# Identity products on TensorE in the waits between stages of a two-block layer kernel

### What does this kernel compute?

```python
def hybrid_layer(x, ...):                      # second block; the first has the same shape of stages
    h = rms_norm(x, ffn1_pre_g)
    x = x + 0.5 * rms_norm(swiglu(h, ffn1_w_gate, ffn1_w_up, ffn1_w_down), ffn1_post_g)
    h = rms_norm(x, mix_pre_g)
    proj = h @ w_in
    q, k, v, z, xbc, dt = jnp.split(proj, IN_SPLITS, axis=-1)
...
    attn = diff_attention(q, k, v, lam, attn_subln_g, lambda_init).astype(x.dtype)
    ssm = ssd_mixer(z, xbc, dt, conv_w, conv_b, dt_bias, a_log, d_skip, ssm_norm_g)
    mixed = jnp.concatenate([attn, ssm], axis=-1) @ w_out
    x = x + rms_norm(mixed, mix_post_g)
    h = rms_norm(x, ffn2_pre_g)
    x = x + 0.5 * rms_norm(swiglu(h, ffn2_w_gate, ffn2_w_up, ffn2_w_down), ffn2_post_g)
    return x
```

### What does the change do?

`keep_turning(out, n)` issues n products of the 128x128 identity with itself, in f32, into a bank that is free. `turn_ahead(stage, n)` claims the second transpose bank of a stage and does so there. Ten calls are put in, with 5, 7, 8, 17, 13, 10, 40, 34, 22 and 32 products. Nothing reads their results; the banks are overwritten later by products or transposes that start anew. The call for ssm stands behind PE's wait for `ssm_y`, the scaled state-space output, and ahead of the transposes of it; the one for mg stands ahead of the transposes that wait for `merged`.

```diff
--- before.py
+++ after.py
@@ -686,6 +686,16 @@
                         last = pe.transpose(t_bank(stage, j)[:, P * q:P * q + P], s, ident[:, :])
                     last.then_inc(t_done, 1)
 
+            def keep_turning(out, n):
+
+                for _ in range(n):
+                    pe.matmul(out[:, 0:P], ident[:, :], ident[:, :], start=True, stop=True)
+
+            def turn_ahead(stage, n):
+
+                t_claim(pe, stage, 1)
+                keep_turning(t_bank(stage, 1), n)
+
             def tiles(src, n):
 
                 return [src[:, tt, P * k:P * k + P] for k in range(n) for tt in range(NT)]
@@ -884,18 +894,22 @@
 
             pa, pb = [[f"{n}{i}" for i in range(4)] for n in ("pa", "pb")]
             claim_all(pa)
+            keep_turning(bank("pa3"), 5)
             new_stream("ya")
             wide_panel(pa, S_WA, range(4))
             pe.wait_ge(yb_ready, 1)
             transposes("yb", tiles(SU, 4))
             claim_all(pb)
+            keep_turning(bank("pb3"), 7)
             new_stream("yb")
             wide_panel(pb, S_WB, range(4, 8), order=BY_HALF)
+            turn_ahead("mg", 8)
             transposes("mg", tiles(XN, NK), waits=lambda j: (merged, 2 + j // 2 * 2))
             new_stream("mg")
             by_token(["ho0", "ho1"], S_WO)
             by_token(["ho2", "ho3"], S_WO + 4)
 
+            turn_ahead("n2", 17)
             transposes("n2", tiles(XN, NK), norm=1)
             new_stream("n2")
             for h in range(PEER_H + 1):
@@ -935,6 +949,7 @@
                 hidden(S_EXP + n, n % 2)
 
 
+            turn_ahead("idx", 13)
             pe.wait_ge(sel_ready, 1)
             transposes("idx", [s[:, tt, :] for s in (I1S, I2S, GS) for tt in range(NT)])
 
@@ -968,6 +983,8 @@
             with pe.Fori(1, BESIDE // FOUR, 1) as i:
                 for s in range(FOUR):
                     beside(i * FOUR + s, s)
+            claim(pe, "ex3")
+            keep_turning(bank("ex3"), 10)
             pe.wait_ge(gate_out, T // ONES)
             pe.wait_ge(gate_mul, T // ONES)
             pe.wait_ge(beside_done, BESIDE)
@@ -1047,11 +1064,13 @@
                 chunk(NF - 2, 0)
                 down(NF - 1, s0 + 3 * NF - 1, s0 + 3 * NF, 1, stop=True)
 
+            turn_ahead("ffa", 40)
             transposes("ffa", tiles(XN2, NK), norm=2)
             new_stream("ffa")
             feed_forward(S_FFA, 0, [f"fa{i}" for i in range(4)])
 
 
+            turn_ahead("mix", 34)
             transposes("mix", tiles(XN2, NK), norm=3)
             new_stream("mix")
             pe.wait_ge(small_split, 2)
@@ -1161,9 +1180,11 @@
             names = [f"wm{i}" for i in range(4)]
             raw_panel(names, [RAW2, RAW2 + 1], [MIXA[:, k] for k in range(4)])
             pe.wait_ge(ssm_y, 1)
+            turn_ahead("ssm", 22)
             transposes("ssm", tiles(XS, NK))
             new_stream("ssm")
             wide_panel(names, S_WM, range(NK), start=False)
+            turn_ahead("ffb", 32)
             transposes("ffb", tiles(XN2, NK), norm=4)
             new_stream("ffb")
             feed_forward(S_FFB, NF, [f"fb{i}" for i in range(4)])
```

### What did one profiled run look like?

One profiled execution on the slowest core, in us unless ns is written; L12 is line 12 of the kernel. 1 busy time (PEld: TensorE's weight loads), 2 busy tenths in 40 slices (PEclk: granted clock), 3 DMA queues, 4 the chain that ended last, 5 costly groups with the idle time before them and its releaser, 6 DMA issues.

```text
span 1693.5 us, 25978 instructions
## 1 busy us (share of the span) xinstructions
PE 1589.4 (94%) x9080; PEld 1372.1 (81%) x9080; DVE 1220.1 (72%) x2048; ACT 796.2 (47%) x1212; POOL 129.0 (8%) x75
## 2 busy tenths in 40 slices
PE   6989889999999999999999999799987989879997
PEld 5778778889998888888888888688877967568886
DVE  4575559979998777677777777677777585367776
ACT  4544355447775434334444444544445553254443
POOL 1000157810000000000000000000001200000000
PEclk9999889999999999999999999899998989889999
DMA  5434434542324555455555555455552322345552
GB/s 199 174 133 165 135 120 170 174 150 101 124 99 159 191 195 198 173 176 196 183 188 197 177 195 204 147 177 196 181 191 83 130 75 100 124 140 195 183 189 99
DMA packets 38953, 270.42 MB, mean 160 GB/s; under 512 B 4705, under 2 KB 5217, under 8 KB 6642
## 3 DMA queue, kind: packets, MB, share of 16 engines
q1 hardware_dynamic: 37296, 266.97, 45.3%
q10 hardware_dynamic: 1602, 2.71, 0.5%
HBM read 268.62 MB, written 1.05 MB: 159 GB/s over the span
## 4 chain that ended last, share of the span: by engine, by line
PE 88%; DVE 7%; ACT 3%; issue 1%; DMA 1%; DVEq 0%; SPq 0%; ACTq 0%
PE ps L697 55%; PE ps L732 17%; PE ps L734 7%; PE ps L944 3%; PE ps L686 1%; DVE wlo L526 1%; PE ps L731 1%; PE ps L803 1%; DMA raw<-in_panels 1%; ACT arena L1221 1%; ACT whi L505 1%; PE ps L1093 1%; DVE XT L1675 0%; DVE arena L2151 0%; PE ps L911 0%
## 5 line engine op out<-in xcount | busy, mean ns | idle before, releaser
L732 PE MATMUL ps<-XT,whi 128*128 128x512 f32 x1200 | 431.5, 400 | 1.9 <-DVE wlo L526 1.9
L697 PE MATMUL ps<-XT,whi 128*128 128x256 f32 x1696 | 315.3, 302 | 5.0 <-DVE wlo L526 5.0
L734 PE MATMUL ps<-XT,wlo 128*128 128x256 f32 x1050 | 296.1, 282 | 0.0
L505 ACT ACTIVATE whi<-raw 128x1024 fp32r<-128x1024 f32 x178 | 187.2, 1057 | 226.3 <-PE ps L697 165.1
L526 DVE TENSOR_TENSOR wlo<-raw,whi 128x1024 fp32r<-128x1024 f32 x156 | 196.0, 1267 | 128.8 <-ACT whi L505 127.3
L697 PE MATMUL ps<-whi,HAh 128*128 128x512 f32 x688 | 269.9, 392 | 5.2 <-DVE HAl L1947 3.0
L697 PEld LDWEIGHTS ps<-XT,whi 128*128 128x128 f32 x1696 | 267.7, 196 | 5.4 <-issue 5.3
L697 PE MATMUL ps<-wlo,HAh 128*128 128x512 f32 x688 | 268.6, 390 | 0.0
L697 PE MATMUL ps<-whi,HAl 128*128 128x512 f32 x688 | 268.3, 390 | 0.0
L732 PEld LDWEIGHTS ps<-XT,whi 128*128 128x128 f32 x1200 | 224.1, 190 | 47.3 <-DVE wlo L526 2.2
L734 PEld LDWEIGHTS ps<-XT,wlo 128*128 128x128 f32 x1050 | 199.9, 190 | 5.9
(11 more groups left out here) (267 smaller groups left out, 2110.4 us busy)
## 6 DMA issues: line engine op xcount, KB each, us to landing
raw<-in_experts SPq DMA_DIRECT2D x128, 1024.0 KB, 4.8
raw<-in_panels SPq DMA_DIRECT2D x58, 1024.0 KB, 4.8
raw<-in_ffa SPq DMA_DIRECT2D x33, 1024.0 KB, 4.8
raw<-in_ffb SPq DMA_DIRECT2D x33, 1024.0 KB, 4.8
arena<-in_row_post ACTq DMA_DIRECT2D x3, 512.0 KB, 3.8
X<-in_x SPq DMA_DIRECT2D x2, 512.0 KB, 5.3
out<-X SPq DMA_DIRECT2D x2, 512.0 KB, 2.7
arena<-in_row_ln ACTq DMA_DIRECT2D x2, 256.0 KB, 8.0
```

The costliest lines, as they stand in the source:

```text
L505: act.activation(whi[:, buf(p), :], half(item_of(p), p % 2), ACT.Copy).then_inc(part_hi, 1)
L697: last = pe.matmul(out, x if w_moving else w, w if w_moving else x, start=start and n == 0, stop=stop and n == 2)
L732: last = pe.matmul(out, wh[:, k], XT[:, k], start=k == 0, stop=k == NK - 1)
L734: pe.matmul(out[:, T:], wl[:, k], XTh[:, k], start=False, stop=False)
```

### How fast was the old version?

| | |
|---|---|
| median of 3 runs | 1690.93 us (1690.29 to 1694.8) |
| the profiled execution, its own time | 1695.54 us |
| its span in the trace | 1693.5 us |
| PE busy | 1589.4 us (94%) |
| DVE, ACT, POOL busy | 72%, 47%, 8% |
| share of the chain that ended last: PE, DVE, ACT | 88%, 7%, 3% |
| mean granted clock of PE | 0.968 |

### What happened to the run time?

About level: a run takes 0.23% less time than it did.

| | |
|---|---|
| the changed kernel, median of 20 runs | 1688.72 us (1686.04 to 1692.42) |
| the kernel before, median of 20 runs | 1693.58 us (1689.48 to 1695.53) |
| ratio, changed to before | 0.9977, 95% interval 0.9968 to 0.9986 |
| the profiled execution of the changed kernel, its own time and its span | 1688.65 us, 1686.8 us |
| mean granted clock in the profiled executions, before and changed | 0.968, 0.986 |

The change gains 0.23%: 3.9 us by the ratio, 4.9 us by the medians, against the 9.4 us between the forecast of 1681.5 us and the time it started from. The measured time lies 0.7 us above the top of the stated range.

What follows compares the result with a forecast made beforehand. DVE and ACT bound the kernel while PE idles, half-clock PE right behind each wait; 1690.9 us minus 14.4 saved behind the waits plus 4.9 for ssm gave 1681.4, predicted as 1681.5 us, range 1677 to 1688.

Steps and rivals of the forecast that it cites:

- ssm: Transposes of the scaled state-space output: PE had no idle time there, so the 22 products lie on the path, adding 4.9 us.
- mg: Stage whose transposes wait for `merged`: DVE or ACT soon bind again, so its filling gains only 1.0 us.
- the long waits stay: At all filled waits: the waits remain and only slow work behind them goes; 40 products take 9.0 of ffa's 9.44 us.
- way to a slower kernel: Identity products fail to hold the clock: long fillings overrun by about 14 us, time near 1710 us; slower by over 0.3%: 0.05.
- the 14.4 us that the other fillings were to save: Sum of forecast gains from slow work removed behind the waits in yb, mg, n2, idx, experts' output, ffa, mix and ffb.
- yb: Stage with transposes at 168.88 us before the change: PE alone binds, so its filling gains 1.7 us.
- n2: Stage with a 4.56 us wait, filled by 17 products: gains about 2.3 us out of the table's 3.8.
- ffb: Stage with a 7.80 us wait, filled by 32 products: gains the same 2.1 us as ffa.
- idx: Stage ahead of the gate products: DVE or ACT soon bind again, so its filling gains only 0.8 us.
- ffa: First feed-forward stage, 9.44 us wait: 1.1 us saved from transposes to first product, 1.0 us in products behind, 2.1 together.
- mix: Stage with an 8.11 us wait, filled by 34 products: gains 3.0 us because its slow stretch is longer.
- the experts' output: Stage at 535.31 us before the change: PE alone binds, so its filling gains 1.4 us.

### Why was the prediction wrong?

**The main cause.** The change gains only 3.9 us of 1693 because one of its ten fillings gives back more than half of what the others bring. The 22 identity products placed behind the wait for the state-space output run when their input has long been finished (1436.92 us), and push the transposes from 1450.84 to 1455.76 us. With these products taken out the kernel took 1683.80 us against 1692.47 before, ratio 0.9953 against 0.9977 with them. The other nine save 8.0 us, by holding TensorE's clock at 1.00 in some of the places where it had been 0.50.

**Right: the direction, the long waits stay, and ssm.** The prediction said that the fillings end before the waits do: the 40 products of the first feed-forward stage took 9.09 us where the wait had been 9.44, and 0.51 us of idleness were left. It priced a product at 0.224 us; these took 0.227. It said that the ssm products add 4.9 us: 4.9 measured. Its way to a slower kernel, that identity products don't hold the clock, did not happen in the fillings themselves (its own terms give an overrun of about 13 us for that, where it said 14).

**The step that failed: the 14.4 us that the other fillings were to save.** The prediction priced the slow work behind the waits that would go at 14.4 us, from one execution, and took it as gained in every one. With the ssm products taken out, so that only these fillings are left, the kernel saved 8.0 us (4.7 to 11.0 by the interval of the ratio). In the pair of traces of before and changed kernel these stages gained 9.0 us; mg fell short of its term by 1.1 us, yb and n2 by 1.0 each, ffb and idx by 0.7, ffa and mix by 0.5. The gain of 0.23% also lies in the band, within 0.3%, that the prediction had given a chance of 0.15.

**Wrong: "ffa gains 2.1, ffb the same, mix 3.0", "n2 about 2.3".** In the pair of traces they gained 1.6, 1.4, 2.5 and 1.3. One part is a size: from first transpose to first product 0.7 us were saved in each of the three long stages ffa, mix and ffb, not the 1.1 taken from ssm. There the eight transposes follow each other; here, at full clock, the first two are done before the second half of the norm is, and the third starts 0.58 us behind the first, 0.16 us of it idle. The other part is a mechanism that the prediction missed: it took a clock that is full at the end of the filling to be full until the products. Among the transposes PE has little to do (0.61 us busy in 2 us of the first feed-forward stage), and behind that the clock fell in some executions although the wait was filled; in n2 it was at 0.50 in 222 to 224 us, behind a wait that was filled. With the three long fillings alone, two traces of the same kernel showed 0.50 behind ffa's filling both times and behind ffb's once; ffa then gained 0.2 to 0.3 us, and the kernel 1.5 to 2.0 us by its ratios instead of 5.2. With six more products in the 1.5 us pause among the transposes of each of the three stages the clock stayed at 1.00 in all of them in the one trace taken, and the median went from 1690.69 to 1687.09 us. That the pause is what lets the clock fall is supported by this and not settled: with the pause left empty ffa held in three traces of five and ffb in two.

**Wrong: "In yb and the experts' output PE alone binds: 1.7 and 1.4".** The slow stretches were real in the one trace that was read, but they come and go. With the three long fillings alone, so with no filling in yb or ahead of the experts' output, one execution ran both at 1.00 and another both at 0.50, with spans of 1684.9 and 1690.0 us. A filling there can gain only in the executions that have the fall. The experts' output gave 1.5 us in the pair of traces, close to the 1.4 forecast, but that is luck of the pair: the kernel without a filling there shows the same 1.5 us in one of its two executions. In yb the filling also costs every time: it stands behind a bank that is read only after 1.35 us of idleness, so that it begins at 171.17 and ends at 172.97 us, while the first product could have started at 171.84 and did at 172.73, 0.9 us later. Of the 1.7 us forecast 0.7 were left, in a pair of executions where the fall was indeed saved.

**Wrong, small: mg and idx.** Forecast 1.0 and 0.8, measured a loss of 0.1 and a gain of 0.1. In mg the clock fell to 0.50 behind the first transposes all the same, later than before; in the kernel with the 22 products moved ahead of the attention output's wait it did not fall there, and mg gained 1.5 us. In idx PE had gained 1.5 us by the gate products, but then stood 0.99 us waiting for ACT.

**Wrong: the starting point.** The forecast subtracted from 1690.93 us, the median of three runs; over 20 runs the kernel before has 1693.58. Of the 7.2 us between forecast and measurement 2.65 are this, and the other 4.6 are the gains above. Runs of one kernel lie up to 6 us apart, and three of them were taken for its middle.

The Trainium skill, "TensorE: Matmul & The Clock Gate", section "Part 1: The HAM clock gate", calls the slow state the default and says "activity releases the throttle"; by that rule a filling that reaches the end of the wait is what gains. The half-length fillings agree: 4.97 us of idleness behind them and 4.80 us to the first product, as with none. The full ones show that reaching the end is not enough: ffa gained 0.2 to 0.3 us in two traces. Of the slow products at a kernel's start the same section says that their number is "run-variable" for one and the same kernel; here the same was seen in the middle of one, where two traces of the kernel with the three long fillings have 10 and 6 matrix products in the same 2 us of the experts' output.

### What carries over to other kernels?

Filling TensorE's waits pays where the slow work behind them is bound by TensorE. A filling that stopped 5 us short of the end of the wait gained nothing here, and one that reached it gained in some executions and not in others; with the short pause among the transposes filled as well the kernel was 3.6 us faster, so fill that too, not just the long wait ahead of it. Put each filling ahead of the wait that it is sized to, and look in the timeline whether the engine was idle at exactly that place: the one that stood where nothing waited cost its whole length, 4.9 us. Before a slow stretch is counted as a gain, look at more than one execution, for a fall of the clock may belong to the execution and not to the kernel: two executions of one kernel had it and did not have it in the same two places, at 1.5 to 1.6 us each.

### What did the runs show of the hardware?

One kernel can differ by several us from execution to execution, and its granted clock with it: with the three long fillings, 12 runs went from 1686.41 us at a mean granted clock of 0.981 to 1695.68 at 0.975, and those of before from 1689.53 at 0.972 to 1695.99 at 0.968. In before's trace the clock fell in yb after 2.02 us of idleness and when PE was already at work again (0.82 in 172 to 174 us), but not in ya after 1.62 us; in another kernel's trace, with no filling in yb either, it stayed at 1.00 there. Identity products in f32 hold 1.00 over 9 us; each is two records and takes 0.227 us (80 records in 9.09 us).
